# The triangular inverses of block 1 in two 64x64 diagonal halves per head, with four keep-busy products a level

**Profile.** How to read it: one execution, slowest core, us unless ns; L and a number is a source line. 1 busy time by engine, 2 the same in 40 slices (tenths; PEclk the granted TensorE clock), 3 DMA queues, 4 the chain that set the end, 5 groups by cost and what they waited for, 6 DMA issues and landing times.

```text
span 4114.3 us, 45747 instructions
## 1 busy us (share of the span) xinstructions
PE 3776.4 (92%) x18548; PEld 3093.8 (75%) x18548; DVE 2330.7 (57%) x3901; ACT 1454.4 (35%) x2267; POOL 86.2 (2%) x124
## 2 busy tenths in 40 slices
PE   4999988899999999888999899887999978987998
PEld 3888677678878887776788787566888867665886
DVE  5656565387765665653776567546233355655334
ACT  3322553232242225532322432635122244354223
POOL 0000000000000000000000000000000000000000
PEclk8999998899999999988999999998999989998999
DMA  6665210246646652101555222011222212202332
GB/s 226 197 189 165 81 52 1 67 154 199 190 139 198 197 166 85 52 1 62 174 175 163 62 72 73 1 41 37 62 66 62 62 41 73 72 28 65 97 98 82
DMA packets 570833, 414.16 MB, mean 101 GB/s; under 512 B 10848, under 2 KB 535392, under 8 KB 569856
## 3 DMA queue, kind: packets, MB, share of 16 engines
q1 hardware_dynamic: 531680, 269.52, 22.4%
q0 software_dynamic: 32640, 125.84, 9.1%
q10 hardware_dynamic: 6304, 15.89, 1.1%
HBM read 407.95 MB, written 2.10 MB: 100 GB/s over the span
## 4 chain that ended last, share of the span: by engine, by line
PE 83%; DVE 8%; ACT 6%; DMA 2%; issue 1%; ACTq 0%; DVEq 0%
PE bank L469 24%; PE bank L470 24%; PE bank L471 24%; PE bank L913 1%; PE bank L639 1%; PE bank L825 1%; ACT L1003 1%; PE bank L630 1%; PE bank L555 1%; DVE OUT L2029 1%; DVE WL L1585 1%; ACT L1005 1%; DVE XC L2031 1%; PE bank L883 1%; DVE CA L2073 1%
## 5 line engine op out<-in xcount | busy, mean ns | idle before, releaser
L469 PE MATMUL bank<-H1H,WH 128*128 128x512 f32 x1856 | 743.1, 400 | 79.6 <-DVE H1L L1654 44.8
L1585 DVE TENSOR_TENSOR WL<-stage,WH 128x1024 fp32r<-128x1024 f32 (+1 forms) x518 | 623.1, 1204 | 252.0 <-ACT WH L996 250.9
L996 ACT CAST WH<-stage 128x1024 fp32r<-128x1024 f32 (+1 forms) x518 | 534.5, 1033 | 559.7 <-DMA stage<-in_w_mlp 250.0
L470 PE MATMUL bank<-H1L,WH 128*128 128x512 f32 x1856 | 730.7, 394 | 0.0
L471 PE MATMUL bank<-H1H,WL 128*128 128x512 f32 x1856 | 730.4, 394 | 0.0
L469 PE MATMUL bank<-HH,WH 128*128 128x512 f32 (+1 forms) x1584 | 568.3, 359 | 44.8 <-DVE HL L1654 26.5
L470 PE MATMUL bank<-HL,WH 128*128 128x512 f32 (+1 forms) x1584 | 563.6, 356 | 0.0
L471 PE MATMUL bank<-HH,WL 128*128 128x512 f32 (+1 forms) x1584 | 562.5, 355 | 0.0
L470 PE MATMUL bank<-GL,WH 128*128 128x512 f32 (+1 forms) x1472 | 545.9, 371 | 0.0
L469 PE MATMUL bank<-GH,WH 128*128 128x512 f32 (+1 forms) x1472 | 545.7, 371 | 0.0
L471 PE MATMUL bank<-GH,WL 128*128 128x512 f32 (+1 forms) x1472 | 545.5, 371 | 0.0
(11 more groups left out here) (383 smaller groups left out, 3800.7 us busy)
## 6 DMA issues: line engine op xcount, KB each, us to landing
ada_w<-in_w_ada POOLq DMA_DIRECT2D x120, 1024.0 KB, 5.5
stage<-in_w_ffn_in SPq DMA_DIRECT2D x176, 512.0 KB, 3.9
stage<-in_w_mlp SPq DMA_DIRECT2D x128, 512.0 KB, 3.7
stage<-in_w_ffn_out SPq DMA_DIRECT2D x64, 512.0 KB, 3.6
stage<-in_w_in SPq DMA_DIRECT2D x46, 512.0 KB, 3.6
stage<-in_w_mix_in SPq DMA_DIRECT2D x40, 512.0 KB, 3.6
stage<-in_w_ffn_out SPq DMA_DIRECT2D x32, 384.0 KB, 3.2
stage<-in_w_mix_out SPq DMA_DIRECT2D x16, 512.0 KB, 5.6
```

Of the source, the lines that this page charges most:

```text
L469: pe.matmul(out, WH[:, s, k, :], hi[:, k, t0:t0 + nt], start=first and k == ks[0], stop=False)
L470: pe.matmul(out, WH[:, s, k, :], lo[:, k, t0:t0 + nt], start=False, stop=False)
L996: act.copy(WH[:, s, 0:kt], stage[:, s, 0:kt]).then_inc(ACT.sem, ACT.tick("w_hi", u))
L1585: v.tensor_tensor(WL[:, s, 0:kt], stage[:, s, 0:kt], WH[:, s, 0:kt].bitcast(F32), ALU.subtract).then_inc(DVE.sem, DVE.tick("w_lo", u))
```

**Old kernel.**

| what | before |
|---|---|
| median of 3 runs | 4112.1 us (4111.2 to 4115.96) |
| profiled execution, its own time | 4115.59 us |
| profiled execution, span | 4114.3 us |
| mean granted TensorE clock | 0.949 of full speed |
| PE busy | 3776.4 us (92%), x18548 |
| PEld (weight loads) busy | 3093.8 us (75%) |
| DVE busy | 2330.7 us (57%), x3901 |
| ACT busy | 1454.4 us (35%), x2267 |
| chain that ended last | PE 83%, DVE 8%, ACT 6%, DMA 2% |

**Computes.**

```
a = sigmoid(a0 + ad @ w_a2);  kk = k * k_k / |k * k_k|
for each position t:   S <- S * w_t  -  (S kk_t) (kk_t a_t)^T  +  v_t k_t^T;   y_t = S r_t
```

**Change tried.** Up to level 5, the blocks that are joined lie within the two 64x64 diagonal quarters of each head's matrix. The change keeps L, its transposes, Z and Q for these levels as [128, 4, 64] tiles: the upper quarter on partitions 0 to 63, the lower on 64 to 127. Each product of a level is two 64x64x64 products, one in rows and columns 0 to 63 of the array and one in 64 to 127. The transposes become ordinary products against a 64x64 identity. Level 6 joins the two halves with one 64x64 product per head for each step, from `low`, the lower left quarter of L. The finished halves are copied into the full Q by ScalarE, level 6 puts the corner there. The keep-busy products go from two to four at levels 2 to 6.

```diff
         def inverse(l, c):                                   # matrix engine
-            L, Tm, Z = (rw_inv[c % 2][:, j] for j in range(3))
-            Q = rw_Q[c // 2][:, c % 2]
+            L, Tm, Z, Q, low = (rw_inv[c % 2][:, j] for j in range(5))
+            def each(b, lhs, rhs, halves=(0, 64)):
+                for h in range(MH):
+                    for s in halves:
+                        m = pe.matmul(bank[b][s:s + 64, h * HD:(h + 1) * HD], lhs[s:s + 64, h, :], rhs[s:s + 64, h, :],
+                                      start=True, stop=True)
+                return m
...
                 if lv > 1:
-                    keep_busy(b1, 2)
+                    keep_busy(b1, 4)
                 pe.wait_ge(DVE.sem, DVE.at("inv_q", l, c, lv - 1))
-                for h in range(MH):
-                    x = pe.matmul(bank[b0][:, h * P:(h + 1) * P], L[:, h, :], Q[:, h, :], start=True, stop=True)
+                last = lv == RW_LEVELS - 1
+                if last:
+                    for h in range(MH):
+                        x = pe.matmul(bank[b0][0:64, h * HD:(h + 1) * HD], low[64:P, h, :], Q[64:P, h, :],
+                                      start=True, stop=True)
+                else:
+                    x = each(b0, L, Q)
                 x.then_inc(PE.sem, PE.tick("inv_z", l, c, lv))
                 for h in range(MH):
-                    x = pe.transpose(bank[b1][:, h * P:(h + 1) * P], Q[:, h, :], ident)
+                    for s in (0,) if last else (0, 64):
+                        x = pe.matmul(bank[b1][s:s + 64, h * HD:(h + 1) * HD], Q[s:s + 64, h, :],
+                                      k_("ident64")[s:s + 64, :], start=True, stop=True)
...
-                for h in range(MH):
-                    x = pe.matmul(bank[b0][:, h * P:(h + 1) * P], Tm[:, h, :], Z[:, h, :], start=True, stop=True)
-                x.then_inc(PE.sem, PE.tick("inv_q", l, c, lv))
+                each(b0, Tm, Z, (0,) if last else (0, 64)).then_inc(PE.sem, PE.tick("inv_q", l, c, lv))
...
         def inverse(l, c):                                   # ScalarE, at the last level
+                if lv == RW_LEVELS - 1:
+                    for s in (0, 64):
+                        act.copy(rw_Q[c // 2][s:s + 64, c % 2, :, s:s + 64], Q[s:s + 64]).then_inc(
+                            ACT.sem, ACT.tick(*(("inv_diag", l, c) if s else ())))
...
         def inverse(l, c):                                   # VectorE
             for x in range(2):
-                v.tensor_tensor(odd_even(Q, x), hb(b0 + x)[:, 2:4], wide(k_("level0T"), 2), ALU.mult).then_inc(
+                for s in (0, 64):
+                    r = slice(s, s + 64)
+                    v.tensor_tensor(odd_even(Q, x)[r], hb(b0 + x)[r, 2:4, r], k_("level0T")[r].unsqueeze(1).broadcast_to(
+                        [64, 2, HD]), ALU.mult).then_inc(DVE.sem, DVE.tick())
...
+            for x in range(2):
+                v.tensor_copy(odd_even(low, x)[64:P], hb(b0 + x)[64:P, 0:2, 0:64]).then_inc(
                     DVE.sem, DVE.tick())
...
+            v.memset(full[64:P, :, 0:64], 0.0).then_inc(DVE.sem, DVE.tick())
...
-                v.tensor_tensor(half(Z, w, 1), half(hb(b0), w, 1), blocks(mask, w), ALU.mult).then_inc(
-                    DVE.sem, DVE.tick("inv_z", l, c, lv))
+                if last:
+                    v.tensor_scalar(Z[0:64], hb64(b0)[0:64], -1.0, None, ALU.mult).then_inc(
+                        DVE.sem, DVE.tick("inv_z", l, c, lv))
+                else:
+                    mask = k_("levels")[:, (lv - 1) * 32:lv * 32].unsqueeze(1).broadcast_to([P, MH, 32])
+                    v.wait_ge(DVE.sem, DVE.at("inv_clear", l, c, lv - 1))
+                    v.tensor_tensor(half(Z, w, 1), half(hb64(b0), w, 1), blocks(mask, w), ALU.mult).then_inc(
+                        DVE.sem, DVE.tick("inv_z", l, c, lv))
...
-                v.tensor_tensor(half(Q, w, 1), half(Q, w, 1), half(hb(b0), w, 1), ALU.add).then_inc(
-                    DVE.sem, DVE.tick(*(("inverses", l, c) if last else ("inv_q", l, c, lv))))
-                if not last:
+                if last:
+                    v.tensor_copy(full[0:64, :, 64:P], hb64(b0)[0:64]).then_inc(DVE.sem, DVE.tick("inverses", l, c))
+                else:
+                    v.tensor_tensor(half(Q, w, 1), half(Q, w, 1), half(hb64(b0), w, 1), ALU.add).then_inc(
+                        DVE.sem, DVE.tick("inv_q", l, c, lv))
+                if lv < RW_LEVELS - 2:
```

More of the change, by code:

```diff
@@ L60 @@
 NCONST = _layout(CONST, [("ident", 128), ("upper_eq", 128), ("lower_eq", 128), ("c64", 128), ("s64", 128), ("sel", 512),
-                         ("blk", 128), ("attmask", 512), ("levels", 6 * 64), ("level0T", 128), ("lower", 128),
-                         ("upper", 128)])
+                         ("blk", 128), ("attmask", 512), ("levels", 5 * 32), ("level0T", 64), ("lower", 64),
+                         ("ident64", 64), ("upper", 128)])
 RW_LEVELS = 7
@@ L194, in build @@
     PR = [region("PRa", KD * T, [P, 4, T]), region("PRb", KD * TT + KD * T, [P, 4, T])]
-    rw_inv = [region("rw_inva", S_FREE + 4096, [P, 3, MH, P]), region("rw_invb", CV_AT, [P, 3, MH, P])]
+    rw_inv = [region("rw_inva", S_FREE + 4096, [P, 5, MH, HD]), region("rw_invb", CV_AT, [P, 5, MH, HD])]
     rw_M = region("rw_M", RW_AT, [P, 2, 3, MH, P])
@@ L418, in hs, with hb64 @@
         return x[64 * (h % 2):64 * (h % 2) + 64, h // 2, c * P:(c + 1) * P]
+    def hb64(j):
+        return bank[j][:, 0:MH * HD].rearrange("p (h n) -> p h n", h=MH)
     def hb(j):
@@ L695, in run_state @@
             pe.wait_ge(DVE.sem, DVE.at("rw_w", l, c))
+            pe.wait_ge(ACT.sem, ACT.at("inv_diag", l, c))
             for h in range(MH):
@@ L1188, in inverse @@
         def inverse(l, c):
-            Tm, b1 = rw_inv[c % 2][:, 1], 2 * (c % 2) + 1
+            Tm, Q, b1 = rw_inv[c % 2][:, 1], rw_inv[c % 2][:, 3], 2 * (c % 2) + 1
             yield
@@ L1195, in inverse @@
                 act.wait_ge(PE.sem, PE.at("inv_t", l, c, lv))
-                to, of = (Tm, hb(b1)) if lv == 1 else (half(t, 1 << lv - 1, 0) for t in (Tm, hb(b1)))
+                to, of = Tm, hb64(b1)
+                if lv > 1:
+                    to, of = (half(t, 1 << lv - 1, 0) for t in (to, of))
+                if lv == RW_LEVELS - 1:
+                    to, of = to[0:64], of[0:64]
                 act.copy(to, of).then_inc(ACT.sem, ACT.tick("inv_t", l, c, lv))
                 yield
+                if lv == RW_LEVELS - 1:
+                    for s in (0, 64):
+                        act.copy(rw_Q[c // 2][s:s + 64, c % 2, :, s:s + 64], Q[s:s + 64]).then_inc(
+                            ACT.sem, ACT.tick(*(("inv_diag", l, c) if s else ())))
                 yield
@@ L1897, in inverse @@
         def inverse(l, c):
-            L, Z = rw_inv[c % 2][:, 0], rw_inv[c % 2][:, 2]
-            Q = rw_Q[c // 2][:, c % 2]
-            b0 = 2 * (c % 2)
+            L, Z, Q, low = (rw_inv[c % 2][:, j] for j in (0, 2, 3, 4))
+            full, b0 = rw_Q[c // 2][:, c % 2], 2 * (c % 2)
             yield
             v.wait_ge(PE.sem, PE.at("inv_a", l, c))
+            if c >= 2:
+                v.wait_ge(ACT.sem, ACT.at("inv_diag", l, c - 2))
             for x in range(2):
-                v.tensor_tensor(odd_even(Q, x), hb(b0 + x)[:, 2:4], wide(k_("level0T"), 2), ALU.mult).then_inc(
+                for s in (0, 64):
+                    r = slice(s, s + 64)
+                    v.tensor_tensor(odd_even(Q, x)[r], hb(b0 + x)[r, 2:4, r], k_("level0T")[r].unsqueeze(1).broadcast_to(
+                        [64, 2, HD]), ALU.mult).then_inc(DVE.sem, DVE.tick())
@@ L1905, in inverse @@
+            v.wait_ge(DVE.sem, DVE.n)
+            v.tensor_tensor(Q, Q, k_("ident64").unsqueeze(1).broadcast_to([P, MH, HD]), ALU.add).then_inc(
+                DVE.sem, DVE.tick())
+            for x in range(2):
+                v.tensor_copy(odd_even(low, x)[64:P], hb(b0 + x)[64:P, 0:2, 0:64]).then_inc(
                     DVE.sem, DVE.tick())
-            v.wait_ge(DVE.sem, DVE.n)
-            v.tensor_tensor(Q, Q, wide(ident), ALU.add).then_inc(DVE.sem, DVE.tick())
             for x in range(2):
-                v.tensor_tensor(odd_even(L, x), hb(b0 + x)[:, 0:2], wide(k_("lower"), 2), ALU.mult).then_inc(
-                    DVE.sem, DVE.tick(*(("inv_q", l, c, 0) if x else ())))
+                for s in (0, 64):
+                    r = slice(s, s + 64)
+                    v.tensor_tensor(odd_even(L, x)[r], hb(b0 + x)[r, 0:2, r], k_("lower")[r].unsqueeze(1).broadcast_to(
+                        [64, 2, HD]), ALU.mult).then_inc(DVE.sem, DVE.tick(*(("inv_q", l, c, 0) if x and s else ())))
@@ L1912, in inverse @@
             v.memset(Z, 0.0).then_inc(DVE.sem, DVE.tick("inv_clear", l, c, 0))
+            v.memset(full[64:P, :, 0:64], 0.0).then_inc(DVE.sem, DVE.tick())
             yield
             for lv in range(1, RW_LEVELS):
-                w = 1 << lv
```

(17 more changed lines are left out.)

**Forecast.** It took the matrix engine as fullest (30.7 and 27.7 of 35 us busy). Matrix engine -14 us and VectorE -14 us less about 3 made 25 us, somewhat under half on the path: -10 us, 4102 us, between 4082 and 4125.

**Effect.** Change in run time: +0.43%.

| what | before | after |
|---|---|---|
| median | 4110.99 us (6 runs, 4107.73 to 4115.96) | 4129.15 us (6 runs, 4114.82 to 4131.98) |
| ratio to before | | 1.0043, 95% interval 1.0023 to 1.0062 |
| profiled execution: its own time, span | 4115.59, 4114.3 us | 4128.68, 4127.4 us |
| mean granted TensorE clock | 0.949 | 0.943 |
| PE busy | 3776.4 us, x18548 | 3776.0 us, x19860 |

What follows compares the result with a forecast made beforehand.

Steps and rivals of the forecast that it cites:

- Four products instead of two: +18 us of matrix engine work: Keep-busy products: two more a level were to cost 0.45 us at 40 levels, +18 us on the matrix engine.
- Half-array products overlap, eight small ones take 0.53 us: Levels 1 to 5: by a factor of 0.6, -0.63 us a level with the transposes, -25 us over 40 levels.
- VectorE's mask: Mask and addition were to fall from 0.42 to about 0.27 us each; with the copy, -14 us over 48 levels.
- Of these 25 us I count somewhat under half on the path: Both engines' net saving of 25 us was to shorten the kernel by 10 us, as engines wait for each other.
- Less about 3 us for the opening of an inverse: VectorE at the inverse's opening: more and shorter instructions were to take back about 3 us of its 14 us saving.
- The strongest way to the other side: Small products do not overlap, being short against weight loads and issue: about 4123 us; slower by over 0.2% had 0.26.

**Why the prediction was wrong.**

The prediction had 4102 us, 10 us faster; the kernel took 4129 us, 1.0043 of the time before. The main cause of the measured loss is the doubling of the keep-busy products. The old kernel with four of them and nothing else changed took 4125 us, 1.0042 of the time before; the change with two of them took 1.0005. There are 80 more of them, 0.22 us each, 18 us by their length, and by the ratios they cost 16 to 17 us. The second cause, nearly as large, is the longer opening of an inverse.

**"Four products instead of two: +18 us of matrix engine work."** Right in size. A pair took 0.45 us and four take 0.89.

**"Half-array products overlap, eight small ones take 0.53 us."** Right in kind and near in size. Eight small products, sixteen instructions, take 0.47 us behind other small ones and 0.61 us behind a full one, and both products with the transposes save about 0.7 us a chain and level, for 0.63 forecast. The sum lacks one term: a full product behind small ones comes 0.2 us later, and the keep-busy products now stand there in both chains. VectorE's mask fell to 0.29 us for 0.27 forecast.

**"Of these 25 us I count somewhat under half on the path."** This step failed. The prediction netted the savings of both engines against the costs and then counted one common share of the net as time. The shares differ. The keep-busy products come in front of each level's first product; of their 18 us, 16 to 17 us reached the end both when they were added to the old kernel and when they were taken from the new one (9 to 14 of them within the stages). The savings reached it to a smaller part. With two keep-busy products and an opening almost as short as before, the small products gained 0.33%, 14 us, against some 28 us saved on the matrix engine in levels 1 to 5 alone (40 times 0.7), beside level 6 and VectorE's shorter masks. Two reasons are seen and not separated. In the changed kernel the chain runs from 605 to 611 us over attention's reduce, exponentials and copies, with nothing of the matrix engine on it; there shorter products only lengthen its wait. And the stages of that kernel spend 52 us at half clock for 22 before.

**"Less about 3 us for the opening of an inverse."** This term was mis-sized. The opening went from 5 to 11 VectorE instructions and from 2.1 to 3.5 us before its first level may start, 11 us over eight openings, and the matrix engine waited for it 21.2 us instead of 8.8. With each pair of half-partition masks made one instruction (the lower half's own quarter left out), the wait fell to 10.7 us and the ratio from 1.0043 to 1.0018, and with two keep-busy products from 1.0005 to 0.9967: 10 to 16 us.

**The strongest way to the other side** was slower by another road: it had the small products not overlapping. They do. Its total, 4123 us, is near the measured one by luck: it put 36 us of costs against 7 saved and counted 60% of that.

**Where the time went.** One profiled execution of each kernel, us: both stages together, the stretch between them, and the stretch from the end of the second stage to the end. Apart from one wait behind the stages, only the stages differ in program.

| kernel | stages | between | behind |
|---|---|---|---|
| before | 249.3 | 1009.4 | 2293.2 |
| before, four keep-busy products | 260.2 | 1009.2 | 2291.3 |
| the change (four) | 258.2 | 1007.8 | 2300.6 |
| the change, two | 244.4 | 1005.4 | 2298.5 |
| the change, none | 239.7 | 1008.6 | 2285.2 |
| the change, short opening | 244.6 | 1007.8 | 2297.2 |
| the change, two and short opening | 236.0 | 1005.7 | 2285.4 |
| the change, filler in the opening | 259.4 | 1009.5 | 2285.5 |

In the stages themselves two more keep-busy products a level cost 9 to 14 us and the longer opening 8 to 14, and the small products save some 13 to 16. The signs are those of the ratios; the sizes are rough, from one execution of each. Behind the stages the lengths differ by up to 15 us. There the three shortest have a granted clock of 0.84 in the first 60 us and the others 0.66 to 0.76. What sets it is open.

**The clock** was not in the forecast. In the two stages the time at 1.2 GHz rose from 22 to 72 us. The added keep-busy products did not bring it there: it is 68 us with two keep-busy products a level, 86 with none, 47 with four and the short opening, and 18 in the old kernel with four. So it came with the small products and their opening. The Trainium skill, "TensorE: Matmul & The Clock Gate", section on HAM oscillation, takes half of the throttled time as the penalty. The spread of equal kernels agrees: from a mean clock of 0.956 to 0.949, about 57 us more at 1.2 GHz (2 x 0.007 of 4107 us), the kernel before took 27 us more. For the 18 us more of it between two and no keep-busy products that would be 9 us of loss, an estimate by that page; no run isolates it. What was measured is the sum: the stages became 4.7 us shorter by taking out products of 17.8 us. What the 50 us more of half-clock time cost the change was not isolated either; with unread products put into the opening of two chunks a layer the ratio was 1.0031, which didn't settle it.

Together, as ratios: keep-busy +0.4 to +0.5%, longer opening +0.25 to +0.4%, small products with their shorter masks and copies -0.25 to -0.35%, clock loss included.

**What to carry to other kernels.**

Don't discount savings and costs by one common share: ask of each where it stands. Filler ahead of a product that could start counts at nearly its full length: here 80 such products, 18 us long, cost 16 to 17 us, while 48 of them put where the engine waited for an opening, 10.7 us long, lengthened the stages by 1.2 us. Filler that guards the clock is to be priced by taking it out: all 160 cost 33 us of kernel time (1.0043 to 0.9963), 18.5 us of it in the stages, and spared 14 us of half-clock time there. Split a profile into the part that was changed and the rest before a difference of medians is laid on the edit: here up to 15 us moved behind the changed stages. When tiles are cut in halves by partition, count the instructions of the elementwise engine, not the elements.

**What the runs showed of the hardware.**

- 64x64x64 float32 products in opposite quarters overlap. In the changed kernel 16 instructions of L651, alternating quarters, take 0.47 us on the chain, 29 ns each. In level 6, with all of a line in one quarter, successive instructions begin 53 to 59 ns apart:

```profile
624.30 0.22 PE L651 MATMUL bank<-const,rw_inva 64*64 64x64 f32 x1
624.30 0.22 PE L644 MATMUL bank<-rw_inva 64*64 64x64 f32 x1
624.36 0.22 PE L651 MATMUL bank<-const,rw_inva 64*64 64x64 f32 x1
624.36 0.22 PE L644 MATMUL bank<-rw_inva 64*64 64x64 f32 x1
```

  There L644 (rows 64 to 127, columns 0 to 63) and L651 (rows 0 to 63, columns 0 to 63) start in pairs at the same time: they share a column half and overlap all the same. The Trainium skill, "TensorEngine Tiling (Array Packing)", section Key Properties, says that different tiles load weights and multiply in parallel; the trace agrees.
- Going from small products to full ones costs 0.2 us: four keep-busy products take 0.89 us behind full products and 1.09 us behind small ones, two take 0.45 and 0.64 us. The way back costs 0.14 us: sixteen small instructions take 0.61 us behind full products and 0.47 us behind small ones.
- A VectorE mask from PSUM takes 0.288 us at 64x128 and 0.286 us at 128x128, and 0.416 us at 128x256: partitions cost nothing, and by a straight line through the two widths over half of a small one, about 0.16 us, is fixed.
- Runs of the same kernel differ together with their clock: of the kernel before, one run took 4094.17 us at a mean clock of 0.956 and one 4121.38 us at 0.949.
- Half clock on a chain of products nearly doubles it: with no keep-busy products the last step of both chains took 1.98 us at 608.33 us, at a granted clock of 0.50, where it takes 1.15 us at the full clock.
